# Projections as seven block products, a long convolution on TensorE, and a residual streamed from memory

### What is the reference?

```python
def hybrid_layer(h, p_i, ...):
    xn = rms_norm(h, norm_g)
    proj = xn @ w_in                                     # (B, S, 15360)
    a_in, a_b, a_c, a_z, b_in, b_z, c_val, c_gate, c_z, gates = split(proj)
    y_a = a_b * causal_dwconv(a_c * a_in, conv_a_w) * silu(a_z)          # 3 taps
    pooled = causal_multiscale_pool(b_in)                # trailing mean of 2, 4, 8, 16, minus the token
    y_b = groupwise(pooled, pool_w) * pool_scale * silu(b_z)
    v = causal_dwconv(c_val * sigmoid(c_gate), conv_c_w) + conv_c_b      # 31 taps, one weight per channel and tap
    y_c = silu(layer_norm(v)) * silu(c_z)
    up = [y @ w_branch_out[i] for i, y in enumerate((y_a, y_b, y_c))]    # three times E -> D
    merged = sum(sigmoid(g_i) * up_i)
    h = h + merged @ w_o
    return h + sigmoid(h @ w_ple_gate) * (p_i @ w_ple_proj)
```

### Which lines change?

A projection with 16 input chunks is no longer 16 matmuls per output chunk. Two output chunks, the two halves of the input channels and the two halves of the 1056 tokens form a 2x2 by 2x2 block product, and it is computed with seven block products in place of eight (Winograd's form). Sums of weight blocks (`sums_a`, `sums_b`) and of operand blocks (`operand_sums`) are made by VectorE in bf16; the products add up in PSUM banks, and between them ScalarE copies the first product to a second bank (`copy`) and a product to SBUF (`p5_out`), and VectorE makes two sums in PSUM (`z_sum`, `d_sum`). Every matmul now streams 264 tokens. The exceptions are the first four gate chunks of a layer (`G`) and the `up` products (K = 1024), which stay plain, with 264 tokens too.

The 31-tap convolution goes to TensorE: shifted copies of the values are laid out by DMA (`G` tensor: 4 shifts x 32 channels on 128 partitions), and per channel chunk 128 matmuls of 32 output columns, at four column positions, add up in PSUM. The residual isn't kept in SBUF: it is read from memory and written back around `w_o` and the embedding. All weights are packed ahead so that a block is one contiguous row per partition, in a ring of three slots. Both layers work on 1056 tokens throughout (before: 1086, 1056 and 1024).

The work is one list, `ITEMS`; each pair of output chunks has two items (`s` = 0, 1), one for each half of a token half. TensorE weaves three items, as the loop shows:

```diff
+def plan():
+    items = []
...
+        def pair(kind, j, b=0, between=()):
+            for s in range(2):
+                items.append((kind, l, b, j, s))
+                if s < len(between):
+                    items.append(between[s])
...
+
+        items += [plain("G", 0), plain("stat", 0)] + [plain("G", c) for c in (1, 2, 3)]
+        pair("cv", 0)
+        pair("cv", 1)
+        pair("cg", 2)
+        items.append(plain("conv", 0))
+        pair("cv", 2)
+        items.append(plain("conv", 1))
+        pair("cg", 3)
+        items.append(plain("conv", 2))
+        pair("cv", 3)
+        items.append(plain("conv", 3))
...
+                    late = ()
+            for k in range(8):
+                pair("mg", k, b, late)
+                late = (plain("up", k, b), plain("up", k + 8, b))
...
-            def proj(key, blk, i, src, R, last, ready=None):
...
-                for k in range(16):
-                    if ready is not None:
-                        pe.wait_ge(*ready(k))
-                    for tt in range(R.nt):
-                        lo = R.lo + tt * R.n
-                        mm = pe.matmul(out=psa[:, base[key] + tt, 0:R.n], lhsT=ring[:, slot, k, i * 128:i * 128 + 128],
-                                       rhs=src[:, k, lo:lo + R.n], start=(k == 0), stop=(k == 15))
-                mm.then_inc(pe_done, pe_at.mark(key, *([("ring", RING[blk])] if last else [])))
...
+            def product(it, n, weights, q, first, *keys):
+
+                S = AS if it[0] == "wo" else XS
+                s = it[4]
+                for k in range(8):
+                    operand(it, q, k)
+                    mm = pe.matmul(out=psa[:, bank(it, n), 0:NQ], lhsT=weights[:, k * 128:(k + 1) * 128],
+                                   rhs=blocks(S)[:, q, k, s * NQ:(s + 1) * NQ], start=(first and k == 0), stop=(k == 7))
+                if keys:
+                    mm.then_inc(pe_done, pe_at.mark(*keys))
+
...
+            def first(i):
+                it = ITEMS[i]
+                if it[0] in SEVEN:
+                    raw_ready(block_of(it))
+                    free(i, 0)
+                    product(it, X, raw_of(it, 0), 0, True, ("P1", it))
...
+            def second(i):
+                it = ITEMS[i]
...
+                pe.wait_ge(dve_done, dve_at["sum", block_of(it), 1])
+                free(i, 1)
+                product(it, DD, sum_of(it, 0), 1, True, ("P5", it))
+                pe.wait_ge(act_done, act_at["copy", it])
+                pe.wait_ge(dve_done, dve_at["sum", block_of(it), 2])
+                product(it, Y, sum_of(it, 1), 4, False, ("P6", it))
+                product(it, X, raw_of(it, 1), 2, False)
+
+            def third(i):
+                it = ITEMS[i]
+                if it[0] in SEVEN:
+                    pe.wait_ge(dve_done, dve_at["Z", it])
+                    pe.wait_ge(dve_done, dve_at["sum", block_of(it), 3])
+                    product(it, Y, raw_of(it, 2), 5, False, ("P7", it))
+                    pe.wait_ge(dve_done, dve_at["sum", block_of(it), 4])
+                    product(it, Z, sum_of(it, 2), 3, False, ("P3", it))
+
+            def fourth(i):
+                it = ITEMS[i]
+                if it[0] in SEVEN:
+                    pe.wait_ge(dve_done, dve_at["D", it])
+                    product(it, Y, raw_of(it, 3), 6, False, ("P4", it), ("end", it))
+
...
+                elif kind == "conv":
...
+                    for n in range(4):
+                        for m in range(8):
+                            for g in range(4):
+                                lo = 28 + NQ * n - 4 * m
+                                mm = pe.matmul(out=psa[32 * g:32 * g + 32, bank(it, n), 0:NQ], lhsT=cw[:, j % 2, g, m, :],
+                                               rhs=G[:, g, lo:lo + NQ], start=(m == 0), stop=(m == 7), tile_position=(0, 32 * g))
+                    mm.then_inc(pe_done, pe_at.mark(("end", it)))
...
+            n = len(ITEMS)
+            for i in range(-2, n):
+                if i >= 0:
+                    third(i)
+                if 0 <= i + 1 < n:
+                    second(i + 1)
+                if i >= 0:
+                    fourth(i)
+                if i + 2 < n:
+                    first(i + 2)
+
...
+            def copy(it):
...
+                act.activation(out=psa[:, bank(it, Y), 0:NQ], in_=psa[:, bank(it, X), 0:NQ], func=AF.Copy).then_inc(act_done, act_at.mark(("copy", it)))
+
+            def p5_out(it):
...
+                act.activation(out=p5[:, AT[it] % 2, :], in_=psa[:, bank(it, DD), 0:NQ], func=AF.Copy).then_inc(act_done, act_at.mark(("p5", it)))
...
-                def conv(n):
-
-                    for _ in range(min(n, taps["added"] - taps["done"])):
...
-                        else:
-                            dve.wait_ge(dve_done, dve_at["conv", l, i, k - 1])
-                            dve.scalar_tensor_tensor(out=da if k < 30 else Vi[:, LO:TL], in0=src, scalar=wt, in1=da, op0=ALU.mult, op1=ALU.add).then_inc(
-                                dve_done, dve_at.mark(("conv", l, i, k)))
...
+            def sums_a(blk):
...
+                dve.tensor_tensor(out=S[:, 0, :], in0=A[:, 2, :], in1=A[:, 3, :], op=ALU.add).then_inc(dve_done, dve_at.mark(("sum", blk, 1)))
+                dve.wait_ge(dve_done, dve_at["sum", blk, 1])
+                dve.tensor_tensor(out=S[:, 1, :], in0=S[:, 0, :], in1=A[:, 0, :], op=ALU.subtract).then_inc(dve_done, dve_at.mark(("sum", blk, 2)))
...
+            def sums_b(blk):
...
+                dve.tensor_tensor(out=A[:, 2, :], in0=A[:, 0, :], in1=A[:, 2, :], op=ALU.subtract).then_inc(dve_done, dve_at.mark(("sum", blk, 3)))
+                dve.wait_ge(dve_done, dve_at["sum", blk, 2])
+                dve.tensor_tensor(out=S[:, 2, :], in0=A[:, 1, :], in1=S[:, 1, :], op=ALU.subtract).then_inc(dve_done, dve_at.mark(("sum", blk, 4)))
...
+            def operand_sums(kind, l, S, lo, hi, *ready):
+
+                B = blocks(S)[:, :, lo:hi, :]
...
+                dve.tensor_tensor(out=B[:, 5], in0=B[:, 3], in1=B[:, 1], op=ALU.subtract).then_inc(dve_done, dve_at.mark(*keys(5)))
...
+                dve.tensor_tensor(out=B[:, 1], in0=B[:, 1], in1=B[:, 0], op=ALU.subtract).then_inc(dve_done, dve_at.mark(*keys(1)))
...
+                dve.tensor_tensor(out=B[:, 4], in0=B[:, 3], in1=B[:, 1], op=ALU.subtract).then_inc(dve_done, dve_at.mark(*keys(4)))
...
+                dve.tensor_tensor(out=B[:, 6], in0=B[:, 2], in1=B[:, 4], op=ALU.subtract).then_inc(dve_done, dve_at.mark(*keys(6)))
...
+            def d_sum(it):
+                dve.wait_ge(pe_done, pe_at["P7", it])
+                dve.tensor_tensor(out=psa[:, bank(it, DD), 0:NQ], in0=psa[:, bank(it, Y), 0:NQ], in1=p5[:, AT[it] % 2, :], op=ALU.add).then_inc(
+                    dve_done, dve_at.mark(("D", it)))
+
+            def z_sum(it):
+                dve.wait_ge(pe_done, pe_at["P6", it])
+                dve.wait_ge(act_done, act_at["p5", it])
...
+                dve.tensor_tensor(out=psa[:, bank(it, Z), 0:NQ], in0=psa[:, bank(it, Y), 0:NQ], in1=p5[:, AT[it] % 2, :], op=ALU.add).then_inc(
+                    dve_done, dve_at.mark(("Z", it)))
...
+            for i in range(-2, len(ITEMS)):
+                it = ITEMS[i] if i >= 0 else ("", 0, 0, 0, 0)
+                before = ITEMS[i - 1] if i >= 1 else ("", 0, 0, 0, 0)
+                blk = BEGINS.get(i + 2)
+                by_dve = i >= 0 and it[0] not in ACT_OUT and it[0] != "turn"
+                if it[0] in SEVEN:
+                    d_sum(it)
+                if by_dve:
+                    out(it, 0)
+                if blk and blk not in OPENERS:
+                    sums_a(blk)
+                gap1(it, before)
+                if 0 <= i + 1 < len(ITEMS) and ITEMS[i + 1][0] in SEVEN:
+                    z_sum(ITEMS[i + 1])
+                if by_dve and it[0] in SEVEN:
+                    out(it, 1)
+                if blk and blk not in OPENERS:
+                    sums_b(blk)
+                gap2(it)
...
+                name = f"raw{n % 3}"
+                if n >= 3:
+                    pool.wait_ge(pe_done, pe_at["end", FINAL_ITEM[BLOCKS[n - 3]]])
+                pool.dma_start(out=raw[:, n % 3, :, :], in_=wb[n].rearrange("p (q c) -> p q c", q=4)).then_inc(landed[name], land_at[name].mark(blk))
```

More of the change, by code:

```diff
@@ L87, in scalar_tensor_tensor, with memset @@
         return self.hang(self.eng.scalar_tensor_tensor(**kw))
+    def memset(self, **kw):
+        self.stand(1)
+        return self.hang(self.eng.memset(**kw))
     def matmul(self, **kw):
         self.stand(1)
-        return self.hang(self.eng.matmul(**kw))
+        return self.hang(self.eng.matmul(skip_group_check=True, **kw))
     def dma_start(self, **kw):
@@ L126, in ring_blocks @@
         for b in range(3):
             if b == 1:
+                pair("bu", 0, 0, late)
+                late = ()
                 for j in range(4):
-                    order += [(l, "bu", j), (l, "bz", j)]
```

(214 more changed lines are left out.)

1511 lines of the change are left out of this document (682 added, 829 removed).

### Where does the old version spend its time?

The page is one execution under the profiler, slowest core; times in us unless marked ns, Lnnn a source line. Parts: engine busy times, 40 slices in busy tenths (PEclk is TensorE's granted clock), DMA queues, the critical chain, the costliest instruction groups (busy, mean ns, idle before and its releaser), DMA issues.

```text
span 2704.6 us, 32951 instructions; the slowest of 8 cores (2697.0 to 2704.6 us)
## 1 busy us (share of the span) xinstructions
PE 2600.6 (96%) x15132; PEld 1471.2 (54%) x15132; DVE 1364.7 (50%) x1201; ACT 400.5 (15%) x382; POOL 213.6 (8%) x206
## 2 busy tenths in 40 slices
PE   3899999999999999999999999999999999999994
PEld 1466666666666666666666655544554444444442
DVE  2576676655855431212447667755566534131235
ACT  2201001101110221012340000101111022101111
POOL 0000000000000000001100000000110000000110
PEclk9899999999999999999999999999999999999997
DMA  7455555546555465466565665555655646556654
GB/s 168 47 69 72 76 65 79 78 64 83 65 71 87 71 103 75 66 78 86 71 114 70 78 78 71 72 77 78 81 68 78 95 69 105 78 75 73 85 71 142
DMA packets 357418, 218.59 MB, mean 81 GB/s; under 512 B 4128, under 2 KB 352288, under 8 KB 357280
## 3 DMA queue, kind: packets, MB, share of 16 engines
q0 software_dynamic: 345760, 188.82, 54.1%
q1 hardware_dynamic: 9408, 24.70, 2.8%
q10 hardware_dynamic: 2112, 2.97, 0.4%
HBM read 393.55 MB, written 11.72 MB: 150 GB/s over the span
## 4 chain that ended last, share of the span: by engine, by line
PE 94%; DMA 3%; DVE 2%; ACT 1%; issue 0%; POOL 0%; ACTq 0%; DVEq 0%; SPq 0%; POOLq 0%
PE psa L91 94%; DMA ring<-w_in 2%; ACT Tt L75 1%; DVE Tt L79 0%; DVE Tt L87 0%; DMA outT<-Tt 0%; DVE xn L87 0%; DVE yb L87 0%; DVE Tt L83 0%; ACT yb L75 0%; DVE h L79 0%; ACT L75 0%; POOL ring L95 0%; DVE yb L79 0%; ACTq L70 0%
## 5 line engine op out<-in xcount | busy, mean ns | idle before, releaser
L91 PE MATMUL psa<-xn,ring 128*128 128x352 bf16 (+2 forms) x11136 | 1897.1, 331 | 8.8 <-DMA ring<-w_in 3.8
L91 PEld LDWEIGHTS psa<-xn,ring 128*128 128x128 bf16 x11136 | 1082.5, 97 | 817.9 <-issue 7.6
L87 DVE SCALAR_TENSOR_TENSOR h<-h,par_s 128x1056 f32<-128x1056 bf16 (+1 forms) x480 | 624.1, 1300 | 13.0
L79 DVE TENSOR_TENSOR Tt<-psa,Tt 128x1056 f32<-128x1056 f32 (+3 forms) x144 | 170.2, 1185 | 689.5 <-PE psa L91 644.9
L75 ACT ACTIVATE Tt<-psa 128x1056 f32<-128x1056 f32 (+2 forms) x216 | 225.2, 1043 | 1683.0 <-PE psa L91 1670.8
L91 PE MATMUL psa<-acc,ring 128*128 128x352 bf16 (+2 forms) x1664 | 299.6, 337 | 52.7 <-DMA ring<-w_in 43.0
L91 PE MATMUL psa<-yb,ring 128*128 128x352 bf16 (+1 forms) x1920 | 343.4, 339 | 0.0
L91 PEld LDWEIGHTS psa<-yb,ring 128*128 128x128 bf16 x1920 | 186.4, 97 | 153.1
L95 POOL DMA_DIRECT2D ring<-w_in x120 | 137.4, 1145 | 1673.3 <-PE psa L91 1672.5
L91 PEld LDWEIGHTS psa<-acc,ring 128*128 128x128 bf16 x1664 | 163.1, 98 | 179.9 <-issue 36.8
L79 DVE TENSOR_TENSOR Tt<-Tt 128x1056 f32<-128x1056 f32 (+7 forms) x74 | 93.3, 1261 | 111.3 <-ACT Tt L75 109.9
(11 more groups left out here) (38 smaller groups left out, 449.0 us busy)
## 6 DMA issues: line engine op xcount, KB each, us to landing
ring<-w_in POOLq DMA_DIRECT2D x120, 1024.0 KB, 10.6
ring<-w_branch_out POOLq DMA_DIRECT2D x24, 1024.0 KB, 9.2
ring<-w_o POOLq DMA_DIRECT2D x16, 1024.0 KB, 10.6
ring<-w_ple_gate POOLq DMA_DIRECT2D x16, 1024.0 KB, 10.7
outT<-Tt SPq DMA_DIRECT2D x16, 512.0 KB, 4.1
h<-xT SPq DMA_DIRECT2D x8, 724.0 KB, 24.2
h<-xT SPq DMA_DIRECT2D x6, 543.0 KB, 6.8
h_keep<-h SPq DMA_DIRECT2D x6, 543.0 KB, 9.0
```

What stands on the lines that cost most here:

```text
L79: return self.hang(self.eng.tensor_tensor(**kw))
L87: return self.hang(self.eng.scalar_tensor_tensor(**kw))
L91: return self.hang(self.eng.matmul(**kw))
```

### What were the times without the change?

| what | value |
|---|---|
| time, median of three runs | 2706.26 us (lowest 2703.31) |
| the profiled execution | 2706.2 us, span of its slowest core 2704.6 us |
| TensorE (PE) busy | 2600.6 us, 96% of the span, 15,132 matmuls |
| weight loads (PEld) busy | 1471.2 us, 15,132 |
| VectorE (DVE) busy | 1364.7 us, 50% |
| ScalarE (ACT) busy | 400.5 us, 15% |
| granted TensorE clock, mean of the core | 0.988 of full speed |
| chain that ended last | PE 94%, DMA 3%, DVE 2%, ACT 1% |

### What happened to the run time?

Run time went up by 2.3%.

| what | before | the change |
|---|---|---|
| time, median | 2704.78 us | 2769.39 us |
| ratio to before | 1 | 1.0226, 95% interval 1.018 to 1.0272 |
| span of the slowest core in the profiled execution | 2704.6 us | 2766.7 us |
| spans of the eight cores in it | 2697.0 to 2704.6 us | 2729.2 to 2766.7 us |
| PE busy, matmuls | 2600.6 us, 15,132 | 2503.9 us, 22,752 |

The kernel became 2.3% slower where 2.8% faster was forecast. The ratio leaves out one far longer run of each kernel (3122.76 and 2917.9 us; in the latter half of the chip ran at a lower clock), and the change's other three took 2756.61 to 2770.67 us.

What follows compares the result with a forecast made beforehand. TensorE was taken to bound the kernel: 2357 us of plain matmuls, 75 convolution, and idle time of 65 start, 40 tail, 22 layer boundary, 10 embedding, 60 late blocks and short waits sum to 2629; predicted 2630 us, range 2540 to 2790.

Steps and rivals of the forecast that it cites:

- the pace: TensorE's plain matmuls: 113.6 ns for each of 264 tokens, weight load hidden; 20,752 of them take 2357 us.
- late blocks and short waits: TensorE idle for 18 late `up` blocks, each loaded in about 9 us, and short waits on sums: 60 us together.
- the start: TensorE idle at the kernel's start, since x and the norm come first, then operand sums: about 65 us.
- the layer boundary: TensorE idle between the layers, where norm and operand sums can no longer hide behind plain gates: some 22 us.
- the tail: TensorE idle at the kernel's end: about 40 us.
- the slow case: Convolution's four column positions run one after another and weight sums hold TensorE up: about 2800 us; slower by over 2%, 0.19.
- The direction: Whole kernel against before: faster by over 2% 0.57, within 2% 0.24, slower by over 2% 0.19.
- the four column positions run together: Convolution's 2048 matmuls on TensorE: 58 us if four run together, 233 one after another; 75 us taken.
- the list of idle time: TensorE's idle terms: start 65 us, tail 40, layer boundary 22, embedding's start 10, late `up` blocks and short waits 60.
- the embedding's start: TensorE idle around the start of the embedding: 10 us.

### Why was the prediction wrong?

**Main cause.** TensorE's own work fell as it should; the time went to waits for what feeds it, and the wait that cost most was the one for the convolution's shift copies. Sixteen of them per channel chunk were issued by one queue, each took it 0.64 us, and the last had landed 17 us after the buffer came free, while the projections between two convolutions fill 12.8 us. So 14 of the 16 convolutions waited, about 3 us each and 44 us in all on the median core, and then ran at a lower clock. With half of the copies issued from a second queue, and nothing else changed, the kernel took 2687.3 us against 2711.4 before, a ratio of 0.9906 in place of 1.0226. With this one wait cut, the change is 0.9% faster than the kernel before in place of 2.3% slower.

**How far off.** I forecast 2630 us, and the kernel took 2769. Set against the pace, the time between each matmul and the next shows 105 of these 139 us on the median core: 44 us of waits for the shift copies and 28 of `w_o`'s products, both without a term; 50 at a lower clock, without a term; 38 too little for late blocks and short waits; 3 in the convolution; and 58 that I had put too high, for the pace, the start, the layer boundary and the tail. The slowest core took 29 us more than the median one. That 2769 still lies in the stated range (2540 to 2790) is luck: the slow case that I had priced, about 2800 us, was column positions one after another and late weight sums, and not late feeds. The direction, faster, was wrong.

**What was right: the pace.** I had forecast 113.6 ns for a matmul of 264 tokens, with its weight load hidden; the trace has 112.6. The Trainium skill, page "TensorE: Matmul & The Clock Gate", section "Back-to-back issue gap", gives N / 2.4 + 2.5 ns for a single matmul at the higher clock, which for 264 is 112.5: the trace agrees. The same section of the Trainium skill says that the formula counts too much for a long stream of weight loads and matmuls, about 131 ns at 512 columns; the streams of this case took 216.7 ns at 512 tokens and 112.6 at 264, so here the formula holds. Seven products in place of eight and 1056 tokens came to 2331 us where I had 2357; some 5 us of that are 48 matmuls that I had counted too many.

**What was right: the four column positions run together.** I took 75 us for the convolution's 2048 matmuls, between 58 and 233. They took 78 us, and 57 with the shift copies in time, so that 75 came out so close is luck: some 20 of the 78 us are the lower clock behind the waits. As the strongest way to the other side I had named, for about 2800 us, that the four positions run one after another and that the weight sums hold TensorE up. The first didn't happen; the second did in part, as shown below. The Trainium skill, page "TensorEngine Tiling (Array Packing)", section "Overview" ("Theoretical Speedup"), puts up to four times on tiles of 32 columns: at full clock 128 matmuls took 3.72 us, 29 ns each, 3.9 times the pace of a full one.

**The step that failed: the list of idle time.** It put 197 us: 65 at the start, 40 in the tail, 22 at the layer boundary, 10 around the embedding and 60 for late `up` blocks and short waits on sums. Start and boundary together were 56 us, less than the 87 I had put, and the tail was 39. But two feeds had no term at all, and a third term was too small.
- The shift copies: 44 us of waits, and some 20 us more in which the convolution ran at a lower clock.
- The residual's way through memory beside `w_o`: 28 us of waits. A store took 11.4 us and a load 8.2, and both must fit behind one another in a slot. With the stores left out `w_o`'s products waited 7 us, and the ratio was 1.0072. Issued from another queue the same stores took 12.1 us, and the kernel was no faster beyond the intervals (1.0188); at the end of the kernel stores of the same size landed in 3.5 us. So the stores themselves are slow beside `w_o`; the queue was not the cause.

**The term that was too small: late `up` blocks and short waits, 60 us.** With the embedding's start (10) I had 70 us; they were 108: 47 for `up`, 44 ahead of the product that the code calls `P7` (the fifth in its order), which waits for the sum `Z` in PSUM, and 17 others. I had set VectorE's load against TensorE's and found it lower, which is true (53% against 91% busy); but a weight sum in front of a short PSUM sum makes that one late. With the weight sums left out the waits ahead of `P7` fell from 44 to 17 us on the median core and the kernel took as long as before (ratio 1.0001). For `up` the mechanism was as forecast, a block loaded in 9.0 us into the slot that the block before had just left.

**The term that was missing: the clock behind a wait.** Outside the convolution matmuls lost 50 us at a lower granted clock, which the forecast had at zero. With the `up` products in another order the waits on the ring of 2 to 3 us became waits of 0.8 us on banks, no shorter in sum (238 us of waits on the median core, 231 before the reorder); yet the time at a lower clock fell from 50 to 29 us, and the ratio to 1.0128. Behind a wait of 3.2 us on the ring 32 matmuls took 5.4 us, behind one of 0.7 us 3.8 us. In these two kernels waits of 2 to 3 us cost more than the same sum in waits of 1 us.

**How the parts add.** The single edits are worth 3.1% (shift copies), 2.2% (weight sums), 1.5% (residual's stores) and 1.0% (ring), and they don't simply add: shift copies, order and store queue together gave 0.9894, the shift copies alone 0.9906. Whether all the waits together, taken away at no price, would have brought the forecast 2630 us wasn't tried.

**The denser stream wasn't throttled as such.** With the waits cut the granted clock rose, from 0.952 to 0.967 over the cores to 0.978 to 0.984. In the profiled execution two of the eight cores had a stretch of 162 us at 0.81; the kernel before had none in its own. In this stretch their matmuls lost 26 us at the lower clock, where two cores without it lost 5 and 6 us in the same time, but they waited less in it (6 us against 14). One of the two was the slowest core, 29 us over the median one; the other was only 2 us over. Cores without it were slower than before too (2729 us and more). What brings such a stretch on stays open.

### What carries over to other kernels?

When a change takes work off the bounding engine, list everything that the shorter work must now be fed by (each buffer with its last reader, the number of DMA issues, their time on the queue and their landing) and compare each cycle with the engine time between two uses; a feed with a cycle of 17 us against 12.8 us of work is a wait however idle the queue looks on average. Many small copies are to be counted by issues, not bytes: 16 issues from one queue took longer here (10.2 us) than 128 small matmuls (3.7 us at full clock), and a second queue gave back 3% of the kernel. A helper engine's busy share says little when short operations that the next product needs stand behind long ones that it doesn't; to put the short ones first is the next thing to try, which was not done here.

### What did the hardware show that was not expected?

- A wait of 4.4 us ahead of 128 small matmuls made them take 6.01 us at a granted clock of 0.61; without the wait they took 3.72 us at 1.00. So this wait had a second price behind it, 2.3 us, about half as much again.
- A shift copy of 66 KB landed in 4.2 to 8.9 us (medians by shift) with 16 in a row on one queue, and in 2.3 to 3.2 us with 8 on each of two: so with more copies in a row on a queue each of them landed later, besides the issue time.
- VectorE's sum of two bf16 tiles of 1024 elements took 682 ns, where in the kernel before a sum of as many elements with a float32 tile took about 1.22 us.
